# Up projections of the ConvFFN: a fourth set of second-level block products per pair of column groups

### Which function is being tuned?

```python
D_MODEL = 1024
D_FF = 4 * D_MODEL

def conv_ffn(h, buf, w_up, conv_w, conv_b, w_down):
    T = h.shape[1]
    u = h @ w_up
    full = jnp.concatenate([buf.astype(u.dtype), u], axis=1)
    c = conv_b + sum(conv_w[j] * full[:, j:j + T] for j in range(CONV_W))
    y = jax.nn.gelu(c[..., :D_FF], approximate=True) * c[..., D_FF:]
    return y @ w_down, full[:, T:]
```

### What was edited?

The sixth product of both groups of a pair (`s4` times `b22`, 2 x 4 instructions against 272 tokens) leaves the first level. In its place a fourth set of second-level products is done, behind the first products and ahead of the fifth ones. It opens no PSUM bank: it accumulates on what the second set left in banks 3 to 5 (`start` is false), so its joined result already holds the second set's part. Copies of the two first-level banks are kept in banks 1 and 2 until the outputs of the part that goes through the gelu are read, so the next pair's first set waits for those reads.

On VectorE there are, per pair, four sums of weights of 128 x 256 more and one set of joins more (four instructions). Its order changes: two of the taps of the convolution are put between the steps of the second set's joins, the new sums alternate with the next pair's first sums, the third set's sums move to the end of the pair, and the sums `s4` are formed with the other sign by a scalar_tensor_tensor. ScalarE has one copy of 128 x 136 more. The tokens' sums for the new set are made once per layer, behind group 2. Cut to its core:

```diff
-DEEP_ORDER = tuple((j, z) for j in (4, 1, 6, 5) for z in range(2))
-DEEP_SUMMED = (0, 2, 1)
+DEEP_ORDER = tuple((j, z) for j in (4, 1, 5) for z in range(2))
...
+        DT3 = [YT[:, k, c:c + 272].rearrange("p (k t) -> p k t", k=2) for k in (30, 31) for c in (0, 272)]
+        DJ = [arena[:, z0_:z0_ + 2 * HALF], arena[:, z0_ + 2 * HALF:z0_ + 4 * HALF]]
...
         def deep_blocks(l, s, n):
+            if n == 3:
+                return WS[0][:, 2, 0:2], WS[0][:, 2, 2:4], WS[1][:, 2, 0:2], WS[1][:, 2, 2:4]
...
-        DEEP_SECOND = [PS[:, 4 + z, 0:HALF] for z in range(2)]
+        DEEP_SECOND = [PS[:, 1 + z, 0:HALF] for z in range(2)]
...
                         if j == 5 and n == 0 and s == DEEP[0]:
                             pe.wait_ge(s_ev, EV0[l] + 7 * (u - 1) + 6)
-                        opens = n != 2 and j in (1, 2, 5)
+                        elif j in (2, 5) and n == 0 and s > DEEP[0]:
+                            pe.wait_ge(s_ev, deep_read(l, 2 * s - 2 + (j == 5), "c12"))
+                        opens = n < 2 and j in (1, 2, 5)
...
                     pe.wait_ge(s_sig1[s % 2], first_sum(l, 2 * s))
-                    pe.wait_ge(s_ev, EV0[l] + 7 * u)
+                    if s == DEEP[0]:
+                        pe.wait_ge(s_ev, EV0[l] + 7 * u)
+                    else:
+                        pe.wait_ge(s_lc, 4 * deep_set(l, s - 1, 3) + 4)
                     deep_products(s, 1)
...
                     for j, z in DEEP_ORDER:
+                        if (j, z) == (5, 0):
+                            pe.wait_ge(s_lc, 4 * deep_set(l, s, 1) + 4)
+                            deep_products(s, 3)
...
-                        elif j == 6:
-                            pe.wait_ge(s_su, su + 4)
-                            onto(DEEP_SECOND[z], s4, b22).then_inc(s_pr, 1)
...
-                def second_seed(s, z):
+                def second_kept(s, z):
                     act.wait_ge(s_pr, deep_done(l, 2 * s + z, 4))
-                    act.wait_ge(s_lc, 4 * deep_set(l, s, 1) + 4)
+                    act.wait_ge(s_lc, 4 * deep_set(l, s, 2) + 4)
                     copy(DEEP_SECOND[z], DEEP_FIRST[z]).then_inc(s_yz, 1)
...
                         convolved(g0 - 2)
                         deep_joins(s, 0)
                         gated(g0 - 2)
-                        convolved(g0 - 1)
-                    deep_joins(s, 1)
+                        tapped(g0 - 1, 0)
+                        tapped(g0 - 1, 1)
+                    deep_joins(s, 1, between=lambda n: tapped(g0 - 1, 2 + n))
+                    deep_joins(s, 2)
                     gated(g0 - 1)
-                    deep_joins(s, 2)
-                    deep_sums(s + 1, 0)
-                    deep_sums(s + 1, 2)
-                    deep_weights(g0 + 2, ("s2",))
+                    if s == DEEP[0]:
+                        deep_weights(g1, ("s4",))
+                    for step in range(4):
+                        deep_sum(s, 3, step)
+                        deep_sum(s + 1, 0, step)
                     second_half_of(s, 0, "c22")
                     deep_sums(s + 1, 1)
                     second_half_of(s, 1, "c22")
+                    deep_weights(g0 + 2, ("s2",))
+                    deep_joins(s, 3)
                     second_half_of(s, 0, "c12")
+                    second_half_of(s, 1, "c12")
                     deep_weights(g0 + 2, ("s4",))
-                    deep_weights(g1 + 2, ("s2",))
-                    second_half_of(s, 1, "c12")
-                    deep_weights(g1 + 2, ("s4",))
+                    deep_weights(g1 + 2, ("s2", "s4"))
+                    deep_sums(s + 1, 2)
```

More of the change, by code:

```diff
@@ L583, in trunk @@
         s_lp, s_ls, s_lc, s_lt, s_xl = (sem(n) for n in ("s_lp", "s_ls", "s_lc", "s_lt", "s_xl"))
-        s_yz, s_yo = s_qe, s_oc
+        s_yz, s_yo, s_l3 = s_qe, s_oc, s_qb
         s_base3 = s_wbk
@@ L2626, in deep_set @@
         def deep_set(l, s, n):
-            return 3 * deep_pair(l, s) + n
+            return 4 * deep_pair(l, s) + n
         def deep_summed(l, s, n):
-            return 4 * (3 * deep_pair(l, s) + DEEP_SUMMED[n])
+            if n == 3:
+                return NP2 + 4 * deep_pair(l, s)
+            return 4 * (3 * deep_pair(l, s) + n)
         def deep_blocks(l, s, n):
+            if n == 3:
+                return WS[0][:, 2, 0:2], WS[0][:, 2, 2:4], WS[1][:, 2, 0:2], WS[1][:, 2, 2:4]
             ka, kg = up_slots(l, 2 * s)
@@ L2644, in deep_done @@
                 return PR0[l] + 7 * (FU * l + g) + j + 1
-            return PR0[l] + 7 * (FU * l + g - g % 2) + 7 + DEEP_ORDER.index((j, g % 2))
+            return PR0[l] + 7 * (FU * l + g - g % 2) + 9 + DEEP_ORDER.index((j, g % 2))
         def deep_read(l, g, what):
@@ L2661, in deep_copied @@
         def deep_copied(l, s, n):
-            return AC0[l] + 3 * (FU * l + 2 * s) + 2 * (n + 1)
+            return AC0[l] + 3 * (FU * l + 2 * s) + (1, 3, 4, 6)[n]
         def deep_seeded(l, s, z):
@@ L3274, in deep_products @@
                     w11, w12, w21, w22 = deep_blocks(l, s, n)
-                    s3, s1, s2, s4 = (DS[n][:, i] for i in range(4))
-                    x = HT[:, 4 * (n == 2):4 * (n == 2) + 4, (n == 1) * HALF:(n == 1) * HALF + HALF]
+                    s3, s1, s2, s4 = (DS[min(n, 2)][:, i] for i in range(4))
+                    x = HT[:, 4 * (n // 2):4 * (n // 2) + 4, (n % 2) * HALF:(n % 2) * HALF + HALF]
                     q = HALF // 2
                     qa, qb = slice(0, q), slice(q, HALF)
-                    t1, t2, t3, t4 = (DT2[i] if n == 2 else DT[:, i, :, n, :] for i in range(4))
-                    b = 3 * (n == 1)
+                    t1, t2, t3, t4 = (DT[:, i, :, n, :] if n < 2 else (DT2, DT3)[n - 2][i] for i in range(4))
+                    b = 3 * (n % 2)
                     for j in DEEP_SETS:
@@ L3285, in deep_products @@
                         if j in (6, 3):
-                            pe.wait_ge(s_ls, deep_summed(l, s, n) + {6: 3, 3: 4}[j])
+                            pe.wait_ge(s_l3 if n == 3 else s_ls, deep_summed(l, s, n) + {6: 3, 3: 4}[j])
                         if j == 5 and n == 0 and s == DEEP[0]:
                             pe.wait_ge(s_ev, EV0[l] + 7 * (u - 1) + 6)
-                        opens = n != 2 and j in (1, 2, 5)
+                        elif j in (2, 5) and n == 0 and s > DEEP[0]:
+                            pe.wait_ge(s_ev, deep_read(l, 2 * s - 2 + (j == 5), "c12"))
+                        opens = n < 2 and j in (1, 2, 5)
                         for k in range(2):
@@ L3312, in deep @@
                         pe.wait_ge(s_lc, 4 * deep_set(l, s - 1, 2) + 4)
-                    pe.wait_ge(s_lt, 8 * l + 4)
+                    pe.wait_ge(s_lt, 12 * l + 4)
                     deep_products(s, 0)
@@ L3316, in deep @@
                     pe.wait_ge(s_sig1[s % 2], first_sum(l, 2 * s))
-                    pe.wait_ge(s_ev, EV0[l] + 7 * u)
+                    if s == DEEP[0]:
+                        pe.wait_ge(s_ev, EV0[l] + 7 * u)
+                    else:
+                        pe.wait_ge(s_lc, 4 * deep_set(l, s - 1, 3) + 4)
                     deep_products(s, 1)
                     pe.wait_ge(s_lc, 4 * deep_set(l, s, 0) + 4)
-                    pe.wait_ge(s_lt, 8 * l + 8)
+                    pe.wait_ge(s_lt, 12 * l + 12)
                     deep_products(s, 2)
                     for j, z in DEEP_ORDER:
+                        if (j, z) == (5, 0):
+                            pe.wait_ge(s_lc, 4 * deep_set(l, s, 1) + 4)
+                            deep_products(s, 3)
                         g = 2 * s + z
                         a11, a12, a21, a22 = up_blocks(l, g)
-                        s2, s3, s4 = (WS[z][:, q] for q in range(3))
+                        s2, s3 = (WS[z][:, q] for q in range(2))
                         su = SU0[l] + 4 * (FU * l + g + FD * l)
@@ L3328, in deep @@
                             pe.wait_ge(s_su, su + 3)
-                            onto(DEEP_FIRST[z], s2, t2).then_inc(s_pr, 1 if z else 7)
+                            onto(DEEP_FIRST[z], s2, t2).then_inc(s_pr, 1 if z else 9)
                         elif j == 1:
@@ L3393, in bank_free @@
                 def bank_free(cp, j):
-                    if cp == 0 and j < 5:
-                        pe.wait_ge(s_lc, 12 * len(DEEP) * (l + 1))
+                    if cp < 2 and j < 5 and (cp == 0 or j >= 3):
+                        pe.wait_ge(s_lc, 4 * deep_set(l, DEEP[-1], 3) + 4)
+                        pe.wait_ge(s_ev, deep_read(l, FU - 1, "c12"))
                     elif cp == 0:
@@ L3399, in bank_free @@
                         pe.wait_ge(s_yo, deep_out(l, DEEP[-1], 0))
-                    elif cp == 1 and j >= 3:
-                        pe.wait_ge(s_ev, deep_read(l, FU - 2 + (j == 4), "c12"))
                     elif cp == 1:
@@ L3777, in deep_copy @@
                     act.wait_ge(s_lp, 3 * e + 1)
-                    if n == 2:
+                    if e >= 2:
```

(110 more changed lines are left out.)

### What did one profiled run look like?

One profiled execution on the slowest core, in us unless ns is written; L12 is line 12 of the kernel. 1 busy time (PEld: TensorE's weight loads), 2 busy tenths in 40 slices (PEclk: granted clock), 3 DMA queues, 4 the chain that ended last, 5 costly groups with the idle time before them and its releaser, 6 DMA issues.

```text
span 2057.2 us, 35400 instructions
## 1 busy us (share of the span) xinstructions
PE 2013.9 (98%) x12822; PEld 1674.8 (81%) x12822; DVE 1542.4 (75%) x3784; ACT 631.6 (31%) x1495; POOL 291.9 (14%) x583
## 2 busy tenths in 40 slices
PE   8999999998899999999999999999999999999998
PEld 7856777787789888888898775778888889988997
DVE  5557996777888888887686885664988888887665
ACT  3006886653322222222000320533422223220002
POOL 1002000000022222231000100420122232220001
PEclk9999999999999999999999999999999999999999
DMA  9128205994336666663355434243366666643544
GB/s 227 59 65 259 74 2 139 265 287 102 126 92 162 156 145 144 152 146 112 105 163 196 148 83 104 72 126 109 121 138 150 148 147 149 158 122 113 154 144 160
DMA packets 313215, 283.98 MB, mean 138 GB/s; under 512 B 44082, under 2 KB 294170, under 8 KB 312274
## 3 DMA queue, kind: packets, MB, share of 16 engines
q1 hardware_dynamic: 275426, 234.60, 39.1%
q0 software_dynamic: 37616, 47.12, 12.2%
HBM read 251.15 MB, written 24.16 MB: 134 GB/s over the span
## 4 chain that ended last, share of the span: by engine, by line
PE 92%; DVE 4%; ACT 2%; issue 1%; DMA 1%; SPq 1%; DVEq 0%; ACTq 0%
PE PS L3300 20%; PE PS L3247 17%; PE PS L3291 13%; PE PS L3468 6%; PE PS L1927 3%; PE PS L2998 3%; PE PS L901 2%; PE PS L3019 2%; PE PS L1719 2%; PE PS L1798 2%; PE PS L829 2%; PE PS L849 2%; PE PS L816 2%; PE PS L1671 2%; PE PS L3186 1%; PE PS L3031 1%
## 5 line engine op out<-in xcount | busy, mean ns | idle before, releaser
L4448 DVE SCALAR_TENSOR_TENSOR arena<-arena,CW 128x560 f32<-128x560 f32 x256 | 190.0, 794 | 34.7 <-ACT arena L3767 34.6
L3767 ACT ACTIVATE arena<-arena,CB,CW 128x560 f32<-128x560 f32 x128 | 105.4, 849 | 205.7 <-DVE arena L4404 161.8
L3300 PE MATMUL PS<-arena,CONST 128*128 128x272 f32 x448 | 111.8, 392 | 0.0
L3300 PE MATMUL PS<-arena 128*128 128x272 f32 x448 | 111.8, 392 | 0.0
L3247 PE MATMUL PS<-arena,ring 128*128 128x272 f32 x448 | 111.3, 392 | 0.0
L3300 PE MATMUL PS<-arena,ring 128*128 128x272 f32 x448 | 107.2, 392 | 0.0
L3300 PEld LDWEIGHTS PS<-arena,CONST 128*128 128x128 f32 x448 | 85.1, 190 | 17.5
L3300 PEld LDWEIGHTS PS<-arena,ring 128*128 128x128 f32 x448 | 85.1, 190 | 17.5
L3247 PEld LDWEIGHTS PS<-arena,ring 128*128 128x128 f32 x448 | 85.1, 190 | 17.5
L4942 POOL COPY arena<-arena 128x16 f32<-128x16 f32 x128 | 47.1, 375 | 357.8 <-DVE arena L4404 298.3
L3291 PE MATMUL PS<-XT 128*128 128x136 f32 x672 | 96.1, 279 | 0.0
(11 more groups left out here) (699 smaller groups left out, 4718.3 us busy)
## 6 DMA issues: line engine op xcount, KB each, us to landing
ring<-in_w_ffn_up SPq DMA_DIRECT2D x64, 1024.0 KB, 7.5
ring<-in_w_ffn_down SPq DMA_DIRECT2D x32, 1024.0 KB, 5.3
ring<-in_w_ffn_down SPq DMA_DIRECT2D x80, 256.0 KB, 3.4
ring<-in_cache_nsa_kv SPq DMA_DIRECT2D x128, 128.0 KB, 6.0
arena<-in_cache_nsa_kv SPq DMA_DIRECT2D x56, 256.0 KB, 6.8
ring<-ring POOLq DMA_DIRECT2D x28, 512.0 KB, 5.5
ring<-in_w_ml_in SPq DMA_DIRECT2D x12, 1024.0 KB, 5.8
arena<-in_cache_nsa_win SPq DMA_DIRECT2D x16, 512.0 KB, 6.9
```

What stands on the lines that cost most here:

```text
L3300: last = mm(dst, lhs[:, k, :], rhs(k), start=False, stop=(k == 3), skip_group_check=True)
L3767: nc.scalar.activation(CV[:, 2 * (g % 2) + ag, :], U[:, 2 * (g % 2) + ag, 2:562], ACT.Identity, bias=cb[:, l, n:n + 1], scale=cw[:, l, 2, ...
L4448: v.scalar_tensor_tensor(out=c, in0=U[:, 2 * (g % 2) + ag, tap:tap + 560], scalar=cw[:, l, tap, n:n + 1], in1=c, op0=ALU.mult, op1=ALU.add)\
```

### How fast was the old version?

| | before |
|---|---|
| median of 3 runs (lowest, highest) | 2059.89 us (2057.74, 2061.68) |
| the profiled execution's own time | 2058.98 us |
| its span | 2057.2 us |
| TensorE busy | 2013.9 us, 98% |
| VectorE busy | 1542.4 us, 75% |
| ScalarE busy | 631.6 us, 31% |
| granted TensorE clock, mean | 0.998 |
| TensorE's share of the chain that ended last | 92% |

### Did it help?

The kernel needs nearly the same time, 0.22% more.

The changed kernel takes 2064.04 us (median of 13 runs, 2060.79 to 2067.66) against 2059.61 us before (13 runs, 2057.74 to 2062.01). The ratio is 1.0022, with a 95% interval of 1.0015 to 1.0030: slower by about 4.4 us, where a gain of 10 us was forecast.

What follows compares the result with a forecast made beforehand. TensorE was taken to bound the pairs: 0.43 us less in each of 28 pairs takes 12 us from 2059.9, about 2048 us. With 1 to 2 us for stalls: 2049.5 us, 2046 to 2058 in 8 cases of 10.

Steps and rivals of the forecast that it cites:

- The count of TensorE's work: On TensorE, per pair: 3.67 us removed, 3.24 us added, so 0.43 us less and a period of 23.96 us.
- VectorE's amount of work: On VectorE, off the bounding path: 23 to 23.7 us of work per pair, within a period of 23.96 us.
- the slack of 0.4 us at the tightest point: In VectorE's instruction order, at the tightest of three soon-wanted results: some 0.4 us spare, so most pairs run at TensorE's pace.
- The allowance: Stalls at either end of the pairs and in single pairs: 1 to 2 us in all.
- The other side that was named: Third set's joins back to VectorE's queue: 24.6 us, VectorE sets the pace, about 2066 us; chance of slower 0.10.

### Why was the prediction wrong?

**What made the kernel slower.** Two waits of TensorE on VectorE: one that costs 0.35 us in nearly every pair, ahead of the third of its four second-level sets (27 waits in the trace), and one of 2.36 us in each layer, at the ninth product of the down projection. The first ate most of the gain in the pairs (0.74 us left of a possible 12), the second added 4.7 us. Together they are some 14 us, and the measured time lies 14.5 us above the forecast. Both went away, but for 0.2 us, when VectorE's instructions were put in another order, with none left out. TensorE's third set waits for VectorE's joins of the first one (the sums that make its result out of seven products). With these joins put ahead of two taps of the convolution, and a gating product moved behind the third set's joins, the changed kernel took 2054.00 us instead of 2064.04; with two sums of hidden values, which the down projection reads, moved forward as well it took 2049.73 us, against 2060.47 us for the kernel before, run beside it.

**The count of TensorE's work held.** The prediction took 3.67 us per pair away for the two sixth products and added 3.24 us for the new set. The new set takes 3.25 us, though it accumulates on old banks, and with both reorderings a pair takes 23.98 us for the 23.96 that were forecast.

**VectorE's amount of work was a little overrated.** It had 23 to 23.7 us per pair by the forecast and has 22.8 us (93.83% of the 24.33 us that a pair of the changed kernel takes).

**The step that failed: the slack of 0.4 us at the tightest point.** The prediction followed VectorE's order by durations, estimated that some 0.4 us were left, and concluded that most pairs run at TensorE's pace. In the trace the way from the fourth set's end (706.50) over its joins, the reads of the kept banks, three sums of weights, four sums for the third set, four taps and the first set's joins to the start of the third set (716.90) takes 10.40 us, and TensorE's own work in between takes 3.66 + 3.25 + 3.25 = 10.16 us. So the slack was -0.24 us, and 0.10 us came on top, since the first matmul behind a wait takes longer (383 ns at most for 279). How the missing 0.64 us are made up is not shown, as the prediction does not list its durations along the chain. The trace shows two things that a sum of instruction times passes over: sums of 128 x 256 that wait for their predecessor on VectorE itself start 0.46 us behind it instead of 0.34, and VectorE's first join behind the fourth set starts 0.27 us after TensorE has gone on to the next product (706.77 against 706.50). The chain has 23 instructions, and the reckoning of it was off by more than the slack that was read from it.

That the wait is owed to this chain was shown by shortening instructions in two places. With 16 instead of 560 columns in two taps behind the first set's joins the kernel took 2065.22 us, and VectorE's busy share fell by 4.7 points for nothing; with the same cut in the two taps ahead of the joins it took 2054.08 us.

**A term that was too small: the hand-over to the down projection.** The prediction allowed 1 to 2 us in all for stalls at either end of the pairs and in single pairs. The two waits at the down projection alone are 4.7 us. VectorE comes out of the pairs 3.9 us later than before, because the last pair's tail (the rest of the new joins, both reads of the kept banks, five sums of weights) stands behind the fourth set, while VectorE is idle for 1.85 us shortly before. TensorE leaves them only 0.65 us later. Moving two sums of hidden values into that gap, and nothing else, brought the distance between the eighth and ninth down product from 4.35 to 2.00 us, and the kernel to 2057.22 us. The allowance would have been enough for the beginnings: there the trace shows one new wait of 0.47 us per layer, for the tokens' sums of the third set.

**The other side that was named was near, in part by luck.** The prediction's way to a slower kernel was a ring from the third set's joins over the first products, the fourth set and its joins back to VectorE's queue, at 24.6 us for a pair and 2066 us. The ring that closed also runs through the fourth set and its joins, but enters TensorE at the third set, at 24.33 us, which is still just under the old period of 24.39 us; by itself it would have made no loss. It was the hand-over that turned "no gain" into "slower", so 2066 us lies near the measured 2064.04 us partly for another reason. The chance of 0.10 for slower was too low for a schedule whose slack was a sixtieth of the period.

### What carries over to other kernels?

- When work moves from a saturated engine to one that is 84% busy, the busy share says little. Write down each ring (producer, helper's queue up to the result, producer again), add the start-to-start distances of the very instructions in it, waits on the engine's own results included. Here the reckoning missed by 0.64 us in a ring of 24.33 us, 2.6%; a slack of that size is no slack until a trace shows it. Put what the saturated engine waits for first in the helper's queue and all the rest behind it.
- To tell "too much work" from "in the wrong place", shorten the same instructions once ahead of the result that is waited for and once behind it.
- Look at the last turn of a loop by itself. What was hidden by the next turn has nothing to hide behind, and a gap there can take work that comes later, as two sums of hidden values here.

The Trainium skill, in Perfetto Trace Analysis, section Optimization Strategy, says to find the gaps on the engine that matters, see what blocks it, and make those dependencies start sooner or complete faster. This case's traces agree with both halves, with the addition that shorter taps helped only ahead of the joins that TensorE waited for (2054.08 us) and not behind them (2065.22 us), and starting the joins sooner helped as much with no work saved (2054.00 us).

### What did the runs show of the hardware?

On VectorE, what an instruction costs depends on whether it waits for the one just ahead of it. After the change eight sums of 128 x 256, alternating between two independent chains, start 0.33 to 0.34 us apart, while dependent ones start 0.45 to 0.46 us apart:

```profile
699.77 0.42 DVE L4517 TENSOR_TENSOR XT<-ring 128x256 f32<-128x256 f32 x1
700.11 0.42 DVE L4519 TENSOR_TENSOR CONST<-CONST 128x256 f32<-128x256 f32 x1
700.44 0.42 DVE L4519 TENSOR_TENSOR XT<-ring 128x256 f32<-128x256 f32 x1
...
702.87 0.42 DVE L4519 TENSOR_TENSOR XT<-ring 128x256 f32<-128x256 f32 x1
703.32 0.42 DVE L4522 TENSOR_TENSOR XT<-XT,ring 128x256 f32<-128x256 f32 x1
703.78 0.43 DVE L4525 TENSOR_TENSOR XT<-ring,XT 128x256 f32<-128x256 f32 x1
```

So a wait for its own last result costs VectorE about 0.12 us in these sums. The Trainium skill, in VectorE: DVE Perf Modes, section The DRAIN you can't avoid, says that a next instruction that is not held starts before the earlier one has emptied the pipe; the starts 0.33 us apart at 0.42 us of length agree.

A tap over 16 columns still takes part of the time of one over 560: when two of the four taps ahead of the joins were cut to 16 columns, the four went from 2.85 to 1.72 us start to start, so the two from about 1.43 to 0.3 us; one of them takes 226 ns. TensorE's granted clock stayed at 1.00 (2.4 GHz) in the window through the waits of 0.24 us, so each cost its own length and the 0.10 us of the longer first matmul, and no clock.
